# A mixer every 64 expert rows and not every 52, with the samples' mixer and finishes 0 to 5 later

## The chip, the cores and the metric

The kernel runs on one core of a Trainium2 chip. The metric is the device time of one launch in microseconds (us), taken as the median of several runs. The profile is one execution, with its own time. Engines: PE is TensorE, DVE is VectorE, ACT is ScalarE, POOL is GpSimd, which also issues the gathers, and SP is SyncE, which issues all other transfers.

## The reference

One step of a one-layer decoder over 1024 prompt positions (8 tiles of 128) and 8 sample positions, in float32, with a model width of 1024. Each position goes through three parts:

```python
x = x + mixed @ w_out            # mixed: window attention (8 heads, 2 kv heads) beside a 31-tap convolution branch
x = x + peer(rmsnorm(x, norm_ffn), peer_wq, peer_sub_keys, peer_u, peer_v)
gate = sigmoid(rmsnorm(x, norm_ple) @ w_ple_gate)
x = x + (p @ w_ple_proj) * gate
```

`peer` picks experts: for each position and each of 8 heads, two lists of 128 key scores are ranked to their best 16, the 256 sums of pairs are ranked to the best 16, and these name 16 of 16384 experts. So every position has 128 experts. For each, a row of `peer_u` is multiplied with the position's normed input, the gelu of that, times a softmax weight, scales a row of `peer_v`, and these are added up. The samples' attention runs over a cache of 128 keys, and their convolution over 30 stored states.

## The kernel before

**Expert rows set the order.** For a tile of 128 positions (one a partition) there are 128 expert rows, so 1024 for the prompt, counted by g = 128 t + j with tile t and row j. For each row one gather of 1 MB (`gather`, line 868) brings, for every position, the u and the v half of its expert (8 KB a partition) into one of 7 slots of a ring. Then VectorE makes the dot product with the normed input (`dot`, line 1611), ScalarE makes the weight from it, and for four rows of five a diagonal matrix of it (`row_weight`, lines 1107 to 1117), and PE adds the weighted v half into a PSUM bank by two products with this diagonal (`add_row`, line 2151). For every fifth row VectorE adds it (line 1623). When the v half has been used, the slot is free and GpSimd may issue the gather for seven rows on.

**Everything else is written into that loop by row number.** Each engine has its own copy of the loop and runs strictly in its program's order. At a row g it first does what is listed for that row and then the row's own work.

- A *ranking* picks the experts of the next tile while this one is worked on. It has four parts a tile, which start at the rows of `RANK_AT` (42, 64, 86, 108, plus `RANK_LATE` for the tiles 1 to 3), and steps at delays given by `DELAY` and `LAST_PART_DELAY`: query products on PE (0 to 6), a copy on ScalarE (8), key scores (10), a copy (12), then on VectorE the lists (14 and 17), the pairs (20 and 23; in the last part 30 and 33) and the naming of the experts (26 and 29; 36 and 39). Ahead of the first part the tile's result is read and normed (`rank_norm` at row 33, `normalise` at 35, both plus the lateness).
- A *mixer* makes the attention and convolution output of one prompt tile and its product with `w_out`. Tiles 0 and 1 are mixed before the loop. Mixer m (2 to 7) starts at row `MIX_AT[m]` (line 70). Counted from there: the squares of the queries at 0, scores at +3 and +6 on PE, `mix_take` at +4 and +7 and `mix_max` at +7 on VectorE, the eight exponentials on ScalarE at +9 (`mix_exp`, line 990), `mix_normalise` on VectorE at +11 (lines 1475 to 1477), transposes and copies at +12 to +15, values at +16, 16 products with `w_out` from +18 to +48, and the sum at +49. SP issues its loads (queries, keys, values, convolution columns, x) and stores the result at +50 (`store_x1`, line 621).
- The *samples' mixer* is number 8. In SP's order its loads stand at +1 (lines 764 to 769) after a wait for the store of mixer 7: the cached keys (`s_keys`, 128 partitions of 8 runs of 512 bytes), the convolution states (`s_hist`, four transfers of 128 partitions of 8 runs of 120 bytes), a bias and the cached values. ScalarE waits for states and keys at +4 (lines 1004 and 1009), VectorE uses them at +6. At +53 SP loads `w_ple_gate` over `w_out`, 4 MB.
- A *finish* makes the last part (gate and `w_ple_proj`) of tile f. Finishes 0 to 6 start at the rows of `FIN_AT`: loads at 0, transposes and squares at +4, 16 gate products from +8 to +38, the sigmoid at +41, the sum at +45 and the store at +47. All need mixer buffers and bank, so they come after the samples' mixer. The finish of tile 7 and of the samples come at the end.

SP's transfers have no row of their own: SP runs ahead in its program until a semaphore stops it. `load_xf(t + 1)`, which stands at row 12 of tile t (33 in tile 1), reads the mixed tile t + 1 back and waits for all mixer results that were issued before it.

Of the kernel before, what the change touches and what calls it, by code (L numbers as in the profile page):

```python
# [65 lines left out]
Z_AT = {use: 2 + 2 * i for i, use in enumerate(LOOP_USES[:23])}  # L66
EARLY_TAPS = 14
LN_AT = 74
MIX_EVERY = 52
MIX_AT = {m: 106 + (m - 2) * MIX_EVERY for m in range(2, NT + 1)}  # L70
FIN_AT = {0: 486, 1: 536, 2: 586, 3: 636, 4: 690, 5: 778, 6: 906}
RANK_LATE = {1: 28, 2: 10, 3: 4}

START = ((0, 1), (1, 1), (2, 2), (4, 1), (5, 2), (7, 1))
# [146 lines left out]
def hymba_step(nc, x_prompt, x_sample, keys_cols, cache_k, cache_v, state_cols, state_conv, p_cols, ps_cols, const_cols, norm_mix,  # L221
# [3 lines left out]
    with ExitStack() as ctx:  # L225
# [331 lines left out]
        def _(sp):  # L557
# [76 lines left out]
            def load_finish(f):  # L634
                if f < LAST:
                    sp.wait_ge(x2_stored, issued["x2"] * 16)
                    if f:
                        sp.wait_ge(y_stored, f * 16)
                    sp.dma_start(xg, x1[f]).then_inc(xg_in, 16)
                if f:  # L640
                    sp.wait_ge(ple_ready, f)
                sp.dma_start(pT, p_cols[f]).then_inc(p_in, 16)

            def store_y(f):
                sp.wait_ge(y_ready, order(f) + 1)
                if f == SAMPLE:
                    sp.dma_start(y_sample[:, 0, :], xf[SAMPLE % 2][0:NB, :]).then_inc(y_stored, 16)
                else:
                    sp.dma_start(y_prompt[0, f * P:(f + 1) * P, :], xg).then_inc(y_stored, 16)
# [97 lines left out]
            for t in range(NT):  # L747
                for j in range(CHOICES):
# [34 lines left out]
                    for f in range(LAST):  # L783
                        if g == FIN_AT[f]:
                            load_finish(f)
                        if g == FIN_AT[f] + 47:
                            store_y(f)
# [94 lines left out]
        def _(act):  # L882
# [244 lines left out]
            def x2_square(f, R):  # L1127
                if f == SAMPLE:
                    x = xf[SAMPLE % 2][0:R, :]
                    act.wait_ge(s_x2, 1)  # L1130
                elif f == LAST:
                    x = xf[LAST % 2]
                    act.wait_ge(x2_ready, NT)
                else:
                    x = xg
                    act.wait_ge(xg_in, (f + 1) * 16)
                if f:
                    act.wait_ge(y_ready, order(f))
                scratch = HP[:, :] if f == LAST else gate
                steps.link(nc.scalar.activation(scratch[0:R, :], x, ACT.Square, accum_out=ssq2[0:R, :]))  # L1140
                nc.scalar.activation(rms2[0:R, :], ssq2[0:R, :], ACT.Sqrt, bias=eps[0:R, :], scale=1.0 / D).then_inc(x2_rms, 1)

            def gate_sigmoid(f):
                act.wait_ge(fin_ready, f + 1)
                act.wait_ge(rstd_ready, f + 1)
                nc.scalar.activation(gate, MB[:, :], ACT.Sigmoid, scale=rstd2).then_inc(fin_copied, 1)
# [82 lines left out]
            for t in range(NT):  # L1229
                for j in range(CHOICES):  # L1230
# [80 lines left out]
                    for f in range(LAST):  # L1311
                        if g == FIN_AT[f] + 4:
                            x2_square(f, P)
                        if g == FIN_AT[f] + 41:
                            gate_sigmoid(f)
# [36 lines left out]
        def _(dve):  # L1352
# [278 lines left out]
            def finish_rstd(f, R):  # L1631
                dve.wait_ge(x2_rms, order(f) + 1)
                if order(f):
                    dve.wait_ge(fin_copied, order(f))
                nc.vector.reciprocal(rstd2[0:R, :], rms2[0:R, :]).then_inc(rstd_ready, 1)

            def finish_gain(f, R):
                bank = QB if f == SAMPLE else MB
                dve.wait_ge(x2T_ready, order(f) + 1)
                dve.wait_ge(x2_rms, order(f) + 1)  # L1640
                TT(x2T[:, :, 0:R], bank[:, :].rearrange("p (k t) -> p k t", t=P)[:, :, 0:R],  # L1641
                   norm_ple_cols.unsqueeze(2).to_broadcast([P, KD, R]), ALU.mult).then_inc(x2T_copied, 1)
# [115 lines left out]
            for t in range(NT):  # L1758
                f, q = t - 1, t + 1
                for j in range(CHOICES):  # L1760
# [70 lines left out]
                    for fin in range(LAST):  # L1831
                        if g == FIN_AT[fin] + 5:
                            finish_rstd(fin, P)
                        if g == FIN_AT[fin] + 6:
                            finish_gain(fin, P)
# [627 lines left out]
```

## Time and profile before

| | |
|---|---|
| median of 3 runs | 3208.98 us (3204.15 to 3213.11) |
| profiled execution | 3212.92 us, span 3211.2 us |
| PE busy | 2586.7 us, 81% |
| DVE busy | 2397.5 us, 75% |
| ACT busy | 1314.0 us, 41% |
| POOL busy | 1010.5 us, 31% |
| DMA moved | 1162.50 MB, mean 362 GB/s |

A busy share is the part of the span in which an engine executed something. The DMA share of a stretch is the mean over 16 DMA engines; values a little over 1 come from how packets are timed. The first dot of the loop starts at 221.9 us and the last at 3181.6 us.

### The profile page before, as it was taken

Reading aid. Unit: us, or ns where it says so; the run is one execution under the profiler, and the core shown is the slowest. Engines: PE = TensorE matmul, PEld = TensorE weight load, DVE = VectorE, ACT = ScalarE, POOL = GpSimd, SP = SyncE. Lnnn points to the kernel's source line nnn. Section 1 sums busy time; section 2 is a strip of 40 time slices with the busy share of each in tenths; the row PEclk is TensorE's granted clock in tenths of the full one; section 3 lists DMA queues with packets and bytes.
Section 4 is the critical chain, followed back from the end, with each engine's and each line's share of the span. In section 5 each row is a group of like instructions: output and inputs, shape, how many; then the busy total and the mean of one; then the engine's idle time right before and its main releaser. Section 6 shows DMA issues by size and latency. Waiting matters only on the chain.

```text
span 3211.2 us, 28086 instructions
## 1 busy us (share of the span) xinstructions
PE 2586.7 (81%) x8230; PEld 1323.7 (41%) x8230; DVE 2397.5 (75%) x5076; ACT 1314.0 (41%) x3609; POOL 1010.5 (31%) x1077
## 2 busy tenths in 40 slices
PE   7878878749697878878697779887798688778978
PEld 6544544324354434543343334433353244324422
DVE  6559969757878877887577877887788768876654
ACT  4323234633534453443343444443443344334433
POOL 1002223313333333333233333333333333333332
PEclk9889989979899999999899989999999899989999
DMA  6336778979999999899899999999999999999996
GB/s 203 135 125 239 250 301 329 335 274 384 374 421 365 422 397 420 344 384 395 342 381 420 410 420 415 407 407 422 413 419 413 413 422 420 419 399 421 374 394 254
DMA packets 187681, 1162.50 MB, mean 362 GB/s; under 512 B 26479, under 2 KB 38335, under 8 KB 54398
## 3 DMA queue, kind: packets, MB, share of 16 engines
q0 software_dynamic: 148608, 1082.20, 83.5%
q1 hardware_dynamic: 38918, 78.51, 6.8%
q8 instruction: 65, 1.06, 0.1%
q14 instruction: 90, 0.74, 0.1%
HBM read 1144.82 MB, written 17.38 MB: 362 GB/s over the span
## 4 chain that ended last, share of the span: by engine, by line
PE 35%; DMA 27%; DVE 23%; ACT 7%; issue 6%; SPq 1%; POOL 1%; ACTq 0%; POOLq 0%; DVEq 0%
DMA ring<-in_peer_uv_dram,chosen 25%; PE VA L2151 19%; DVE ring L1611 7%; PE QB L2125 4%; DVE xf L1623 3%; DVE mix L1392 2%; PE MB L2200 1%; PE VA L1917 1%; DMA out_dram<-v_rows 1%; PE MB L1917 1%; ACT mix L990 1%; DVE top_i L1542 1%; DVE ranks L1546 1%; PE MB L2033 1%; DVE best_i L1542 1%
## 5 line engine op out<-in xcount | busy, mean ns | idle before, releaser
L2151 PE MATMUL VA<-ring,diag 128*128 128x512 f32 x3276 | 1662.6, 645 | 497.2 <-ACT diag L1117 495.5
L868 POOL DMA_INDIRECT ring<-in_peer_uv_dram,chosen x1024 | 991.6, 968 | 2147.3 <-PE VA L2151 1190.9
L1611 DVE CUSTOM_DVE_ANT_0 ring<-ring,HP 128x1024 f32<-128x1024 f32 x1024 | 1231.3, 1217 | 519.2 <-DMA ring<-in_peer_uv_dram,chosen 510.8
L2151 PEld LDWEIGHTS VA<-ring,diag 128*128 128x128 f32 x3276 | 627.6, 202 | 1385.9 <-ACT diag L1117 711.9
L1107 ACT ACTIVATE dots<-dots 128x1 f32<-128x1 f32 x1024 | 206.3, 201 | 1428.7 <-DVE dots L1611 1414.1
L1117 ACT ACTIVATE diag<-ident,dots 128x128 f32<-128x128 f32 x819 | 328.9, 402 | 87.6 <-PE VA L2151 10.3
L1110 ACT ACTIVATE dots<-dots,gates 128x1 f32<-128x1 f32 x1024 | 301.5, 294 | 33.3
L1623 DVE SCALAR_TENSOR_TENSOR xf<-ring,dots,xf 128x1024 f32<-128x1024 f32 x205 | 262.4, 1280 | 6.1 <-ACT dots L1110 5.4
L2125 PEld LDWEIGHTS QB<-hT,wq_hi 128*128 128x128 f32 x1024 | 130.0, 199 | 50.2 <-issue 50.2
L2125 PE MATMUL QB<-hT,wq_hi 128*128 128x128 f32 x1024 | 129.9, 282 | 17.3 <-issue 17.3
L2125 PEld LDWEIGHTS QB<-hT,wq_lo 128*128 128x128 f32 x1024 | 127.5, 196 | 31.0 <-issue 30.9
L2200 PE MATMUL MB<-w_mix,mix 128*128 128x512 f32 x256 | 133.7, 615 | 2.9 <-DVE mix L1641 2.9
L2125 PE MATMUL QB<-hT,wq_lo 128*128 128x128 f32 x1024 | 127.4, 279 | 0.0
L1917 PE MATMUL MB<-wq_hi,w_mix 128*128 128x512 f32 (+1 forms) x288 | 103.4, 515 | 18.0 <-DVE w_mix L1368 10.1
L1392 DVE SCALAR_TENSOR_TENSOR mix<-w_mix,const_cols_sb,mix 128x768 f32<-128x768 f32 x116 | 113.6, 1013 | 0.6 <-DVE top_f L1561 0.3
L1107 ACT ACT_TABLE_LOAD x83 | 106.5, 1283 | 1.5
L2033 PE MATMUL MB<-w_mix,mix 128*128 128x512 f32 x192 | 99.6, 603 | 0.0
L1917 PEld LDWEIGHTS MB<-wq_hi,w_mix 128*128 128x128 f32 x288 | 58.3, 204 | 63.8 <-issue 38.3
L1611 DVE DVE_READ_ACCUMULATOR2_ANT dots<- 128x1 f32 x1024 | 83.8, 82 | 0.0
L1539 DVE MAX8 top<-ranks 128x8 f32<-128x128 f32 x256 | 62.8, 284 | 13.1 <-ACT ranks L1086 10.7
L2200 PEld LDWEIGHTS MB<-w_mix,mix 128*128 128x128 f32 x256 | 48.4, 199 | 53.2 <-issue 50.0
L1542 DVE FIND_INDEX8 top_i<-top,ranks 128x8 uint32<-128x128 f32 x256 | 70.0, 285 | 0.0
(344 smaller groups left out, 1966.4 us busy)
## 6 DMA issues: line engine op xcount, KB each, us to landing
ring<-in_peer_uv_dram,chosen POOLq DMA_INDIRECT x1024, 10.2
w_mix<-in_w_in_blocks_dram SPq DMA_DIRECT2D x28, 512.0 KB, 3.9
mix<-in_x_prompt_dram SPq DMA_DIRECT2D x12, 512.0 KB, 7.4
wq_lo<-in_wq_heads_dram SPq DMA_DIRECT2D x4, 1024.0 KB, 21.8
wq_hi<-in_wq_heads_dram SPq DMA_DIRECT2D x4, 1024.0 KB, 18.5
w_mix<-in_w_ple_gate_dram SPq DMA_DIRECT2D x1, 4096.0 KB, 33.7
x<-xf SPq DMA_DIRECT2D x7, 512.0 KB, 8.4
xf<-x SPq DMA_DIRECT2D x7, 512.0 KB, 8.5
```

The source lines that it names most:

```text
L868: nc.gpsimd.indirect_dma_start(rows[slot(turn)], None, peer_uv, bass.IndirectOffsetOnAxis(ap=index, axis=0)).then_inc(landed[slot(turn)], 16)
L1107: steps.link(nc.scalar.activation(dot, dot, ACT.Gelu))
L1110: nc.scalar.activation(dot, dot, ACT.Copy, scale=gates[:, t % 2, k:k + 1]).then_inc(weights_ready, 1)
L1117: nc.scalar.activation(diag[:, n % DIAGS, :], ident[:, :], ACT.Copy, scale=dot).then_inc(diag_ready, 1)
L1392: ins = nc.vector.scalar_tensor_tensor(out=out, in0=src, scalar=w, in1=out, op0=ALU.mult, op1=ALU.add)
L1542: last = nc.vector.max_index(out_i[:, m, part8], out[:, m, part8], values[:, m, :])
L1611: nc.vector.tensor_tensor_reduce(out=u_row(turn), in0=u_row(turn), in1=HP[:, :], scale=1.0, scalar=0.0, op0=ALU.mult, op1=ALU.add, accum_o ...
L1623: nc.vector.scalar_tensor_tensor(out=x, in0=v_row(turn), scalar=weight, in1=x, op0=ALU.mult, op1=ALU.add).then_inc(vd_used, 1)
L1917: last = nc.tensor.matmul(out[:, 0:width(chunk)], weights[:, k, :], hTc[:, k, :], start=(k == 0), stop=(k == KD - 1))
L2125: last = nc.tensor.matmul(QB[:, at:at + P], wq(k, m), hT[:, k, :], start=(k == 0), stop=(k == KD - 1))
L2151: last = nc.tensor.matmul(VA[:, c:c + BANK], diag[:, n % DIAGS, :], v_row(turn)[:, c:c + BANK], start=v_turn(t, k) == 0, stop=v_turn(t, k) ...
L2200: last = nc.tensor.matmul(bank[0:R, c:c + BANK], x2T[:, k, 0:R], w_mix[:, k, c:c + BANK], start=(k == 0), stop=(k == KD - 1))
```

## The change

Two lines of constants. `MIX_AT` follows from the first: mixers 2 to 7 and the samples' (8) start at rows 106, 158, 210, 262, 314, 366 and 418 before, and at 106, 170, 234, 298, 362, 426 and 490 after. The finishes 0 to 5 begin at other rows, finish 6 stays.

```diff
 LN_AT = 74
-MIX_EVERY = 52
+MIX_EVERY = 64
 MIX_AT = {m: 106 + (m - 2) * MIX_EVERY for m in range(2, NT + 1)}
-FIN_AT = {0: 486, 1: 536, 2: 586, 3: 636, 4: 690, 5: 778, 6: 906}
+FIN_AT = {0: 560, 1: 610, 2: 660, 3: 710, 4: 760, 5: 810, 6: 906}
 RANK_LATE = {1: 28, 2: 10, 3: 4}
```

## Rows read from the trace of the kernel before

**Rows 1.** The page: DMA slices, chain by engine and line, gathers to landing.

```profile
DMA  6336778979999999899899999999999999999996
...
PE 35%; DMA 27%; DVE 23%; ACT 7%; issue 6%; SPq 1%; POOL 1%; ACTq 0%; POOLq 0%; DVEq 0%
DMA ring<-in_peer_uv_dram,chosen 25%; PE VA L2151 19%; DVE ring L1611 7%; PE QB L2125 4%; DVE xf L1623 3%; DVE mix L1392 2%; PE MB L2200 1%; PE VA L1917 1%; DMA out_dram<-v_rows 1%; PE MB L1917 1%; ACT mix L990 1%; DVE top_i L1542 1%; DVE ranks L1546 1%; PE MB L2033 1%; DVE best_i L1542 1%
...
ring<-in_peer_uv_dram,chosen POOLq DMA_INDIRECT x1024, 10.2
```

**Rows 2.** Windows: busy us by engine (count), PEclk, DMA share, GB/s; starts, between, late.

```profile
823.00:884.00 61.00, 41.58 (x136) 20.74 (x135) 49.98 (x99) 34.07 (x89) 16.61 (x18) 0.83 0.90 360
968.00:1026.00 58.00, 42.05 (x167) 24.05 (x168) 51.62 (x123) 31.73 (x84) 16.27 (x18) 0.91 0.92 366
1113.00:1172.00 59.00, 45.49 (x135) 22.16 (x135) 48.45 (x105) 31.94 (x85) 18.87 (x20) 0.86 0.96 388
1253.00:1317.00 64.00, 49.23 (x194) 29.31 (x193) 54.79 (x131) 32.44 (x87) 17.04 (x19) 0.89 0.87 343
1405.00:1469.00 64.00, 46.32 (x202) 27.61 (x200) 54.29 (x123) 32.86 (x85) 17.92 (x19) 0.93 0.87 348
1550.00:1623.00 73.00, 47.42 (x193) 28.46 (x194) 35.03 (x64) 31.12 (x89) 16.85 (x18) 0.84 0.86 308
1469.00:1550.00 81.00, 64.14 (x132) 25.07 (x132) 59.06 (x107) 32.94 (x99) 31.59 (x33) 0.95 1.01 422
1712.00:1761.00 49.00, 30.96 (x102) 15.61 (x100) 30.54 (x67) 15.73 (x47) 14.17 (x15) 0.93 1.02 418
1761.00:2980.00 1219.00, 992.52 (x2929) 479.91 (x2930) 951.70 (x2016) 507.20 (x1463) 450.45 (x469) 0.93 1.01 414
```

**Rows 3.** Timeline of mixer 6 on ScalarE and GpSimd: start, us, instruction, idle before.

```profile
1283.87 1.28 ACT L990 ACT_TABLE_LOAD   x1
...
1291.19 1.28 ACT L1107 ACT_TABLE_LOAD   x1
...
1297.31 0.94 POOL L868 DMA_INDIRECT ring<-in_peer_uv_dram,chosen  x1 [8.41 <-PE VA L2151]
```

**Rows 4.** Timeline of VectorE: ends of a lists, pairs, naming step; a normalise.

```profile
1267.11 0.48 DVE L1539 MAX8 top<-ranks 128x8 f32<-128x128 f32 x2
...
1270.11 0.18 DVE L1561 CAST top_f<-top_i 128x32 f32<-128x32 uint32 x1
...
1278.47 0.42 DVE L1569 TENSOR_TENSOR ranks<-top 128x256 f32<-128x256 f32 x1
...
1281.57 1.22 DVE L1611 CUSTOM_DVE_ANT_0 ring<-ring,HP 128x1024 f32<-128x1024 f32 x1
...
1432.27 0.17 DVE L1586 TENSOR_SCALAR part_i<-best_i 128x32 uint32<-128x32 uint32 x1
...
1434.20 0.69 DVE L1591 TENSOR_REDUCE second_key<-ranks 128x32 f32<-128x512 f32 x1
...
1435.55 1.21 DVE L1611 CUSTOM_DVE_ANT_0 ring<-ring,HP 128x1024 f32<-128x1024 f32 x1
...
1551.17 1.28 DVE L1532 SCALAR_TENSOR_TENSOR hq<-xf,small,gain 128x1024 f32<-128x1024 f32 x1
```

**Rows 5.** Timeline of SP's issues and ScalarE at the samples' mixer.

```profile
1541.10 0.32 SPq L621 DMA_DIRECT2D x<-mix  x1
1548.77 0.59 SPq L764 DMA_DIRECT2D mix<-in_keys_cols_dram  x1
...
1578.87 0.26 ACT L1005 ACTIVATE mix<-s_small 128x32 f32<-128x32 f32 x1 [18.88 <-DMA mix<-in_state_cols_dram]
```

**Rows 6.** DMA queues, packets, MB, share: 1553 to 1557, then 1573 to 1577.

```profile
q0 software_dynamic: 202, 1.52, 92.9%
q1 hardware_dynamic: 204, 0.10, 9.1%
...
q1 hardware_dynamic: 2639, 0.31, 53.7%
```

## The prediction, made before the change was run

> **What bounds the kernel now.** I read four views in this order. The page's chain of waits names no single engine: PE, DMA and DVE share it, and its largest line is the gathers of expert rows into the ring [rows 1]. The slices say which of them is the floor: from the eleventh of 40 on the DMA engines are at nine tenths or more, but for a few at eight [rows 1]. So I put the DMA share beside the program's stages, stretch by stage [rows 2]. Between two mixers it is 1.01 at 422 GB/s, through the late stretch with all seven finishes 1.01 at 414 GB/s, and in the 4 MB gate load after the samples' mixer 1.02. From mixer 3 to the last tile it falls below 1 only at the start of each mixer, about 20 expert rows long. The bytes are the same before and after, so while the queue is otherwise full a microsecond in which the DMA engines idle is a microsecond of time, and the sum can be made in idle DMA time: (1 - share) x length of the six stretches is 6.1, 4.6, 2.4, 8.3 and 8.3 us for mixers 3 to 7 and 10.2 us for the samples' mixer, 39.9 us together [rows 2]. Mixer 2 stays at row 106 and is left out.
>
> Why they idle, in mixer 6 and 7: ScalarE runs the eight exponentials of a mixer in one piece, from the table load at 1283.87 to the next one at 1291.19 and 1.28 us more, 8.6 us in which no row gets its weight; PE then frees no ring slot, and GpSimd waits 8.41 us before its next gather [rows 3]. VectorE waits for these exponentials before its normalising step, and ahead of that it may be held by the ranking of the next tile's experts, which stands first in the same row [rows 4].
>
> **The change part by part.** Mixer m moves from row 106 + 52(m-2) to 106 + 64(m-2). Number of instructions, bytes and order inside a mixer stay. A tile has 128 rows, so what changes is the row of the tile on which a mixer starts: before 30, 82, 6, 58, 110 for mixers 3 to 7 and 34 for the samples; after 42, 106, 42, 106, 42 and 106. With the ranking's own rows (42, 64, 86, 108 plus a delay, plus 10, 4 and 0 for the tiles 2, 3 and 4) this says which ranking steps fall on VectorE into rows +2 to +11 of a mixer, between its first score and its normalising.
>
> Their prices [rows 4]: a lists step from 1267.11 to 1270.29, 3.2 us; a pairs step from 1278.47 to 1281.57 (the next dot), 3.1; the first naming step, the same five operations as 1432.27 to 1434.89, 2.6; the second with the gates, 1432.27 to 1435.55, 3.2; a normalise 1.28, with its reciprocal 1.4.
>
> Before: mixer 5 has no such step and idles 2.4 us. Mixer 3 has two pairs steps (6.2 us of VectorE) and idles 6.1; mixer 4 two lists (6.4) and 4.6; mixer 6 two lists and two pairs (12.6) and 8.3; mixer 7 a pairs and both namings (8.9) and 8.3. So 2.4 us plus half of the VectorE time gives 5.5, 5.6, 2.4, 8.7 and 6.9, 29.1 against the measured 29.7. I use that rule; its ends are a weight of nothing (every mixer at the mean, 5.9) and of one.
>
> After: mixer 3 meets the two namings of tile 1 at +2 and +5 and the normalise of tile 2 at +3: 7.2 us, so 6.0. Mixer 4 meets lists at +4 and +7 and pairs at +10: 9.5 us, 7.2. Mixer 5 meets only PE's query products (+4 to +10) and no VectorE step: 2.4. Mixer 6 meets pairs at +4 and +7 and a naming at +10: 8.8 us, 6.8. Mixer 7, queries at 0 to +6 and nothing on VectorE: 2.4. Sum 24.8 against 29.7: 4.9 us less.
>
> **The samples' mixer.** Its loads are issued by SP right after the store of mixer 7's result (store at 1541.10, loads from 1548.77 [rows 5]), and ScalarE needs the state at its row +4: it waits 18.88 us, to 1578.87. Now 12 rows more lie between store and need, 31 us at 2.6 us a row (469 gathers in 1219 us [rows 2]). That looks like the end of the wait. It is not, by the rows of the queues: the keys' load is 1024 runs of 512 bytes and the state 4096 runs of 120 bytes, and while gathers are in flight SP's queue gets one packet for each packet of the gathers, 204 against 202 in 4 us [rows 6], 51 a microsecond. Only when the gathers dry up does it move 2639 in 4 us, 660 a microsecond. The keys alone took the 24 us to 1573, and the state went in the dry stretch after it, which is the stall. In 31 us more, 31 x 51 = 1580 of the 4096 state runs go earlier; the other 2516 take 3.8 us in the dry stretch and not 6.2, so the stall ends 2.4 us sooner. The 1580 cost 0.537 x 4 x 16 / 2639 = 13 ns of one DMA engine each, 1.3 us of all 16, now in busy time. Net 1.1 us gained. The bounds are nothing and the whole idle above mixer 5's, 10.2 - 2.4 = 7.8 us; the packet rows are nearest, and I take 1.1.
>
> The Trainium skill (DMA: Bandwidth & Descriptors, "Queues, rings and completion order") says otherwise: a DMA engine drains a whole packet, typically some 9 to 17 descriptors, from one ring before it switches. By it the 120-byte runs would go many at a turn, the state would be there before row +4, and the stall would be gone; that is the second case below. This case's rows speak against it, 204 to 202, though what they show is mostly the 512-byte runs.
>
> **Moves that I cost at nothing.** SP's order: a mixer's loads and stores (some 1.8 MB) pass the reloads of tiles 3 and 4 at rows 268 and 396; each of these waits for the results stored so far, now one fewer, and each result that it reads was stored over 45 rows earlier. SP then stands longer on the state loads, with nothing behind them but the samples' own until the store at row 516. GpSimd's queue holds gathers alone and its order stays. Finishes 0 to 4 go back by 74 rows at first and 70 at last, 5 by 32: the late stretch with seven of them at seven places of a tile holds a share of 1.01, so they hide behind the gathers and do so elsewhere; a finish that met no cover would cost at most what the plain mixer does, 2.4 us, six of them 14. Finish 0 needs the gate weights 30 rows after their load is issued, before it was 28. No wait is added: what was 3 rows between the end of a mixer and the next one's first product is now 15, but no share under 1 was there to win.
>
> Sum: 4.9 + 1.1 = 6.0 us less. The profiled execution took 3212.92 us (span 3211.2 and 1.7 around it), so 3206.9 of that; it lies 3.9 over the median of 3208.98, from which the forecast is 3203. What a measurement of this kernel can tell from no change is about 0.3%, 9.6 us.
>
> **The rivals.** (1) The state lands in time: the samples' mixer falls to 2.4, 7.8 us less, with the 4.9 of the others 12.7, so 3196; if the steps at +2 to +5 of mixer 3 cost nothing either, 3193. For it: 31 us of lead for a stall of 19, and that few of the 204 were 120-byte runs. Against it: 204 to 202. Chance 0.25. The Trainium skill, in the section of DMA: Bandwidth & Descriptors named above, would have it so. (2) Slower: three mixers now start at row 106, and in mixers 4 and 6 a lists or a pairs step falls into the very row +7 of the last score and the maximum. There VectorE makes no dot for over 7 us, and 8.6 us of exponentials follow; before no step lay in that row. The ring holds 7 rows, 18.2 us, of which a gather is 10.2 in flight [rows 1], so 8.0 us is the cover, and from there on each microsecond of ranking is paid in full: 9.6, 11.9 and 11.2 us in mixers 3, 4 and 6, with 2.4 twice 37.5 against 29.7, and 5.8 more for the namings at +6 and +9 in the samples' mixer: 13.6 us, 3223. For it: mixer 7 lies over the rule by 1.4. Against it: mixer 6 had 12.6 us of ranking and paid half. Chance 0.13. (3) The place in the tile does not matter, each mixer costs the mean of 5.9 and the samples' stall its 10.2: nothing changes, 3209. Mixer 5 against mixer 6 speaks against it. Chance 0.12.
>
> **How the numbers follow.** The forecast has the remaining 0.50, with its own range of 3196 to 3212. Faster by over 0.3% (under 3199.4) are rival 1 and the lower end of the forecast: 0.29. Slower (over 3218.6) is rival 2 and a little of an unpaid finish: 0.14. The rest, 0.57, is within 0.3%. The range reaches from rival 1 to near rival 2: 3191 to 3219.
>
> **What would show it.** Right: idle DMA time at mixers 5 and 7 near 2.4 us, at 4 and 6 near 7; ScalarE still waiting over 12 us for the state, with one packet of SP's queue for each of the gathers' before; shares of 1.0 at all finishes. Wrong: a wait for the state under 5 us (rival 1); a share under 0.8 over the starts at row 106, with GpSimd waiting over 10 us for a freed slot (rival 2); mixers 5 and 7 as dear as 4 and 6 (rival 3).

## The result, and the profile after

| | before | after |
|---|---|---|
| median in the same session | 3213.92 us (10 runs, 3204.15 to 3230.42) | 3232.02 us (10 runs, 3220.26 to 3242.29) |
| profiled execution, span | 3212.92, 3211.2 us | 3228.65, 3226.9 us |

The ratio is 1.0045, 95% interval [1.003, 1.0061]; it goes by the means of the ten runs each, and the medians lie 18.1 us apart. By the ratio that is 14.5 us more, where 6.0 less were forecast; 3232 lies above the range of 3191 to 3219.

The page of after, the lines that answer to [rows 1]:

```profile
DMA  6336788979999999999999999999999999999996
...
DMA ring<-in_peer_uv_dram,chosen 25%; PE VA L2151 17%; DVE ring L1611 8%; PE QB L2125 4%; DVE xf L1623 3%; DVE mix L1392 2%; PE VA L1917 1%; PE MB L2200 1%; DMA out_dram<-v_rows 1%; PE MB L1917 1%; SPq L766 1%; ACT mix L990 1%; DVE best_i L1542 1%; DVE top_i L1542 1%; DVE ranks L1546 1%
```

The bound is the same, and the bytes are (1162.50 MB). New among the chain's largest lines is SP's line 766, the issue of the samples' states: 39.3 us in the chain's longer pieces, where before has 25.5. The slices are too coarse for 14 us; the windows over the starts of the mixers 3 to 7 and the samples', in the lengths of [rows 2] but for 1 us at mixer 3, then the stretch between mixer 7 and the samples', then two places in the late stretch (busy us by engine, granted clock, DMA share, GB/s):

```profile
859.00:919.00 60.00, 47.99 (x175) 28.61 (x176) 42.71 (x78) 34.35 (x86) 16.81 (x17) 0.83 0.85 326
1038.00:1096.00 58.00, 43.48 (x172) 25.26 (x171) 50.67 (x122) 30.77 (x79) 17.33 (x18) 0.89 0.88 345
1218.00:1277.00 59.00, 50.51 (x213) 30.52 (x212) 41.01 (x80) 31.68 (x87) 18.92 (x20) 0.91 0.91 363
1392.00:1456.00 64.00, 54.53 (x211) 32.11 (x210) 53.72 (x128) 30.85 (x87) 18.21 (x20) 0.87 0.89 350
1570.00:1634.00 64.00, 53.91 (x207) 30.99 (x208) 50.27 (x111) 32.29 (x92) 20.87 (x22) 0.92 0.92 367
1743.00:1816.00 73.00, 52.89 (x187) 31.14 (x187) 51.95 (x128) 34.25 (x94) 17.86 (x19) 0.79 0.82 308
1634.00:1743.00 109.00, 93.25 (x308) 47.60 (x306) 93.75 (x226) 41.44 (x128) 40.57 (x43) 0.95 1.02 419
...
2192.00:2230.00 38.00, 27.53 (x49) 10.85 (x48) 31.11 (x65) 16.85 (x42) 11.68 (x13) 0.78 0.93 379
2582.00:2620.00 38.00, 27.92 (x73) 12.58 (x72) 22.56 (x33) 17.35 (x44) 11.00 (x12) 0.91 0.92 365
```

(1 - share) x length, as in the prediction: 9.0, 7.0, 5.3, 7.0, 5.1 and 13.1 us, together 46.5 where before had 39.9 and the forecast wanted some 34. And two finishes, 1 and 4 (the last two lines), now stand in stretches below 1: 2.7 and 3.0 us. That is 12.3 us of new idle DMA time against 15.7 us between the two profiled executions.

For many kernels side by side I use a finer count of the same thing: windows of 3 us whose share is below 0.95, (1 - share) x 3 added up, over 26 rows for a mixer and 50 for a finish. One execution's count moves by some us: the changed kernel, run twice, gave 57.5 and 63.4 over rows 158 to 960.

| kernel | mixers 3 to 7, samples' | finishes 0 to 5 | rows 158 to 960 | ratio to before |
|---|---|---|---|---|
| before | 6.7, 5.9, 2.9, 9.4, 8.4, 11.0 | 2.4 | 48.3 | 1 |
| after | 9.9, 7.5, 5.7, 7.4, 5.8, 13.0 | 7.0 | 57.5 | 1.0045 |
| after, again | 13.3, 8.2, 5.8, 8.0, 6.2, 13.9 | 7.2 | 63.4 | 1.0047 |
| finishes only | 9.0, 6.8, 3.1, 9.9, 7.8, 10.4 | 7.7 | 56.9 | 1.003 |
| samples' mixer and finishes | 7.1, 6.3, 2.7, 10.2, 8.6, 7.5 | 5.4 | 48.4 | 1.0004 |
| other finish rows | 10.3, 8.1, 6.3, 7.6, 6.5, 11.0 | 1.5 | 53.3 | 1.001 |
| ranking later | 11.3, 7.7, 2.4, 5.9, 5.6, 10.4 | 4.9 | 49.7 | 1.0006 |
| two finishes on the norm | 13.4, 7.4, 5.1, 7.9, 5.9, 10.8 | 6.8 | 58.3 | (one execution) |
| old mixers, late samples' | 7.2, 5.0, 2.6, 8.8, 9.7, 8.2 | 2.6 | 45.9 | 0.996 |
| mixer 3 later | 4.9, 8.4, 4.1, 8.3, 3.9, 10.4 | 6.1 | 46.4 | (one execution) |
| the same, timed | 4.4, 7.1, 5.4, 7.9, 4.0, 11.8 | 8.0 | 51.9 | 0.9987 |
| clear of the ranking | 5.3, 9.0, 4.3, 6.8, 4.0, 10.8 | 1.1 | 42.0 | 0.9969 |

Time and idle DMA time go together through the table: a straight line through the ten ratios gives an estimated 1.3 us of time for 1 us of idle, and "old mixers, late samples'" and "the same, timed" are 6 to 7 us quicker than it. The same work on the same rows differs too: the samples' mixer of after, with the same steps beside it, has 13.0, 13.9, 11.0 (other finish rows) and 10.8 (two finishes on the norm).

### The profile page after: what moved, and what is told of

Same layout as the page of the kernel before. It is cut to its first block, busy times and chain, and to the rows that moved or that the text cites. A ratio compares the mean times of both kernels' runs of the same rounds, so it can differ in the third digit from the quotient of the medians.

```text
span 3226.9 us, 28080 instructions
## 1 busy us (share of the span) xinstructions
PE 2613.3 (81%) x8230; PEld 1333.8 (41%) x8230; DVE 2399.0 (74%) x5076; ACT 1308.2 (41%) x3605; POOL 1013.6 (31%) x1077
## 2 busy tenths in 40 slices
DMA packets 187682, 1162.50 MB, mean 360 GB/s; under 512 B 26480, under 2 KB 38336, under 8 KB 54399
## 4 chain that ended last, share of the span: by engine, by line
PE 33%; DMA 27%; DVE 23%; ACT 8%; issue 6%; SPq 1%; POOL 1%; ACTq 0%; POOLq 0%; DVEq 0%
DMA ring<-in_peer_uv_dram,chosen 25%; PE VA L2151 17%; DVE ring L1611 8%; PE QB L2125 4%; DVE xf L1623 3%; DVE mix L1392 2%; PE VA L1917 1%; PE MB L2200 1%; DMA out_dram<-v_rows 1%; PE MB L1917 1%; SPq L766 1%; ACT mix L990 1%; DVE best_i L1542 1%; DVE top_i L1542 1%; DVE ranks L1546 1%
## 5 line engine op out<-in xcount | busy, mean ns | idle before, releaser
L2151 PE MATMUL VA<-ring,diag 128*128 128x512 f32 x3276 | 1682.8, 652 | 478.5 <-ACT diag L1117 475.9
L2151 PEld LDWEIGHTS VA<-ring,diag 128*128 128x128 f32 x3276 | 635.0, 205 | 1376.1 <-ACT diag L1117 699.7
L1917 PE MATMUL MB<-wq_hi,w_mix 128*128 128x512 f32 (+1 forms) x288 | 104.5, 520 | 18.2 <-DVE w_mix L1368 10.3
L1917 PEld LDWEIGHTS MB<-wq_hi,w_mix 128*128 128x128 f32 x288 | 58.6, 205 | 64.8 <-issue 39.3
```

The source lines that it names most:

```text
L1917: last = nc.tensor.matmul(out[:, 0:width(chunk)], weights[:, k, :], hTc[:, k, :], start=(k == 0), stop=(k == KD - 1))
L2151: last = nc.tensor.matmul(VA[:, c:c + BANK], diag[:, n % DIAGS, :], v_row(turn)[:, c:c + BANK], start=v_turn(t, k) == 0, stop=v_turn(t, k) ...
```

## The experiments

The theory after the result: a mixer or a finish idles the DMA by the ranking's steps that stand in its rows, on whichever engine, and the change put some of them together. The rivals: each part has its own price wherever it stands, or the samples' transfers are what is paid.

**The finishes alone.** The pitch back to 52, the finishes as changed:

```diff
-MIX_EVERY = 64
+MIX_EVERY = 52
```

> The mixers stay at every 52 rows as before; only finishes 0 to 5 stand at the changed kernel's rows. Theory A (the loss is in two places: in the profile of the changed kernel the starts of mixers 3 to 7 and the samples' idle the DMA 51 us against 46, and two finishes, at rows 654 and 804, idle it some 5 us that the kernel before does not have): this one is 0.15 to 0.25% slower than before (5 to 8 us), with idle DMA time of 4 to 7 us between rows 548 and 886 against 2. Rival B (only the mixers' places count, the finishes hide anywhere): within 0.1% of before, idle there under 3 us.

Measured: 3224.45 us (12 runs) beside 3215.69, ratio 1.003 [1.0013, 1.0047], and 7.7 us of idle DMA time at the finishes: theory A, each a little over what it said; rival B is outside the interval. What was costed at nothing is two thirds of the loss (by the interval, about a third to all of it). The groups of the finish's first sum on VectorE, in before and in after (busy, mean ns, then idle before it with its releaser), say who is waited for:

```profile
L1646 DVE TENSOR_TENSOR mix<-mix,MB 128x1024 f32<-128x1024 f32 x7 | 8.5, 1219 | 6.9 <-PE MB L2163 6.9
```

```profile
L1646 DVE TENSOR_TENSOR mix<-mix,MB 128x1024 f32<-128x1024 f32 x7 | 8.5, 1220 | 11.0 <-PE MB L2163 11.0
```

In after, 5.81 of these 11.0 us fall in finish 4 and 4.09 in finish 1. Finish 4 first. The timeline of after on ScalarE there (start, us, instruction):

```profile
2588.89 1.28 ACT L1146 ACT_TABLE_LOAD   x1
...
2591.20 1.05 ACT L1069 ACTIVATE hq<-xf 128x1024 f32<-128x1024 f32 x1
...
2592.36 1.28 ACT L1070 ACT_TABLE_LOAD   x1
...
2593.96 1.28 ACT L1107 ACT_TABLE_LOAD   x1
2595.26 0.20 ACT L1107 ACTIVATE dots<-dots 128x1 f32<-128x1 f32 x1
```

and on VectorE:

```profile
2603.56 1.22 DVE L1646 TENSOR_TENSOR mix<-mix,MB 128x1024 f32<-128x1024 f32 x1 [5.81 <-PE MB L2163]
```

and the windows of after (columns as before):

```profile
2592.00:2596.00 4.00, 0.00 (x0) 0.00 (x0) 2.77 (x5) 3.82 (x8) 0.94 (x1) 1.00 1.01 422
2596.00:2600.00 4.00, 3.66 (x5) 1.53 (x6) 1.75 (x4) 2.36 (x9) 0.19 (x1) 0.62 1.01 422
...
2604.00:2608.00 4.00, 3.76 (x15) 1.89 (x13) 3.97 (x5) 0.66 (x3) 1.41 (x1) 1.00 0.47 189
```

Finish 4 begins at 760, so its sigmoid (+41) is at row 801, and that is row 33 of tile 6, where `rank_norm` stands. ScalarE does both in one piece, with three table loads: 6.4 us without a row's weight. PE has nothing to do in the four us from 2592, makes up the rows' products at a granted clock of 0.62 after that, and is late with the eight products for the finish's sum, for which VectorE stands 5.81 us without a dot. The gathers in flight cover that until 2600; over 2604 to 2608 the DMA share is 0.47.

Finish 1 (610) has its sum at row 655, between the last pairs step of the ranking of tile 5's experts (653), its exponential (655) and its naming. Windows of 4 us there, of after:

```profile
2198.00:2202.00 4.00, 0.16 (x1) 0.16 (x1) 3.51 (x7) 3.80 (x8) 0.88 (x1) 0.50 1.02 424
2202.00:2206.00 4.00, 4.00 (x5) 1.69 (x6) 3.86 (x10) 1.35 (x5) 0.16 (x2) 0.50 1.01 422
2206.00:2210.00 4.00, 4.00 (x8) 1.62 (x7) 0.24 (x2) 3.71 (x7) 0.83 (x1) 0.77 1.00 403
2210.00:2214.00 4.00, 4.00 (x11) 1.78 (x10) 3.63 (x5) 0.15 (x2) 1.48 (x2) 1.00 0.37 153
```

and PE's timeline:

```profile
2201.84 3.78 PE L2151 MATMUL VA<-ring,diag 128*128 128x512 f32 x4 [6.53 <-ACT diag L1117]
2205.41 4.81 PE L2163 MATMUL MB<-mix,dist 128*128 128x512 f32 x8
```

The columns read as a chain: VectorE is busy with pairs and ScalarE with the sigmoid, PE waits 6.53 us for a weight, comes back at a granted clock of 0.50, its products take longer for that, and VectorE, busy 0.24 us of the next four, waits for them. The gathers in flight cover it until 2210 and then no more.

**Other rows for the finishes**, in the changed kernel:

```diff
-FIN_AT = {0: 560, 1: 610, 2: 660, 3: 710, 4: 760, 5: 810, 6: 906}
+FIN_AT = {0: 562, 1: 614, 2: 664, 3: 714, 4: 764, 5: 818, 6: 906}
```

> The changed kernel with its finishes at rows 562, 614, 664, 714, 764, 818 and 906, that is on the rows of a tile (50, 102, 24, 74, 124, 50, 10) on which the kernel before had them. Theory A: some 5 us faster than the changed kernel, ratio to before near 1.003, and no finish with its sum waiting over 2.5 us for the product on PE. Rival B: as the changed kernel, 1.0045.

Measured: 3222.31 us, ratio 1.001 [0.9988, 1.0031]: more was won back than the 5 us of theory A, whose 1.003 the interval just holds; rival B's 1.0045 lies outside. The same two stretches:

```profile
2192.00:2230.00 38.00, 29.52 (x59) 11.55 (x57) 32.88 (x63) 16.75 (x46) 14.47 (x15) 0.91 1.01 420
2582.00:2620.00 38.00, 32.23 (x115) 16.86 (x113) 25.05 (x37) 20.55 (x51) 14.51 (x15) 1.00 1.00 409
```

Two to eight rows later the finishes are nearly free again: 1.5 us of idle time instead of 7.0. So a finish has no price of its own; its row has. And not every step of a ranking beside it costs: at 614 finish 1 still has a pairs step at +39, the ranking's exponential at +41 and the namings at +42 and +45, and idles 0.0 us.

**The samples' mixer late, pitch 52**, finishes as changed:

```diff
-MIX_EVERY = 64
+MIX_EVERY = 52
 MIX_AT = {m: 106 + (m - 2) * MIX_EVERY for m in range(2, NT + 1)}
+MIX_AT[NT] = 490
```

> Mixers 2 to 7 stay at every 52 rows, the samples' mixer stands at row 490 and the finishes as in the changed kernel. The samples' loads are then issued at row 417 and have 77 rows, some 200 us, before they are needed; at one packet for each packet of the gathers (51 to 56 a us) the 5120 runs take 95 us, so the wait for the state is gone. Theory A: wait for the state under 1 us, idle DMA time at the samples' start 5 to 7 us and not 13.5 (what is left is two lists steps at its rows +16 and +19), mixers 3 to 7 as before (35 us), the finishes 5 us more than before: together the ratio is 0.999 to 1.001. Rival B (finishes hide): 0.997 to 0.998. Rival D (the samples' stall is not a matter of the lead): a wait of 15 to 19 us stays, ratio 1.002.

Measured: 3215.54 us, ratio 1.0004 [0.9984, 1.0023]; its loads are issued as early as before, and the need is 72 rows later. SP's issues in this kernel (lines are one higher):

```profile
1549.49 0.59 SPq L765 DMA_DIRECT2D mix<-in_keys_cols_dram  x1
1550.13 58.37 SPq L767 DMA_DIRECT2D mix<-in_state_cols_dram  x4
```

Beside the gathers the four state transfers hold SP for 58 us, and ScalarE no longer waits for the state at all, so rival D falls; the mixer's idle time is 7.5 us, a little over theory A's 5 to 7, instead of 10.4 with the finishes alone. The whole ratio differs from that run's by 0.26%, some 8 us, but the intervals overlap, and 3 us of idle time are all that is seen at the place itself.

**The changed kernel a second time**, with no edit, for the spread:

> The changed kernel once more, as a measure of how far times and idle DMA stretches differ between executions: ratio 1.003 to 1.006; idle DMA time at the starts of mixers 3 to 7 and the samples' 48 to 54 us, and of the finishes 5 to 8, if what its first profile shows belongs to the kernel and not to that execution.

Measured: 3229.6 us (9 runs), ratio 1.0047 [1.0026, 1.0068], so the loss stands. The idle time came out at 55.4 us for the mixers, a little over the 48 to 54, and 7.2 for the finishes.

**The ranking moved from the mixers**, in the changed kernel:

```diff
-RANK_LATE = {1: 28, 2: 10, 3: 4}
+RANK_LATE = {1: 28, 2: 10, 3: 28, 4: 28, 5: 8, 7: 4}
```

> The changed kernel's mixers and finishes, with the ranking of tiles 3 and 4 later by 24 and 28 rows, of tile 5 by 8 and of tile 7 by 4; read place by place against the changed kernel's two profiles. Theory A (a mixer or a finish idles the DMA where the ranking's steps stand on the same rows): mixers 5 and 7, which start at row 42 of a tile and then have no ranking beside them, fall from 5.7 to 6.2 us of idle to about 3, what mixer 5 had in the kernel before; the finish whose sigmoid stood on the row of tile 7's rank_norm (row 801) no longer idles, 0 to 1 us and not 3.2 to 3.9; the one at rows 651 to 655, from which tile 5's naming and exponentials do not move (it is tile 6's ranking that runs there from row 673), keeps some 1 to 3 us unless the last part of the ranking of tile 5, now 8 rows later, leaves its rows. Rival E (what idles there is the mixer's and the finish's own chain, wherever it stands): mixers 5 and 7 stay near 6, the finish at row 801 stays near 3.5. Mixer 6 and the samples' mixer meet other steps than before and may go either way by 3 us each, so the time may lie anywhere from 1.001 to 1.006.

Measured: 3219.45 us, ratio 1.0006 [0.9985, 1.0027], just under the 1.001 to 1.006 expected. The finishes stand where they stood, and finish 4, with the norm now at +45, falls from 3.2 us of idle time to 1.0, finish 1 from 2.9 to 0.5; finish 5, with a lists step at +40 and +43 now, rises from 0.2 to 2.6. Then the mixers. What after does in mixer 5, on PE:

```profile
1230.87 2.31 PE L2125 MATMUL QB<-hT,wq_lo 128*128 128x128 f32 x16
...
1234.74 1.95 PE L2125 MATMUL QB<-hT,wq_lo 128*128 128x128 f32 x16
1236.62 1.99 PE L1983 MATMUL MB<-mix 64*128 64x256 f32 x8
```

on VectorE:

```profile
1234.14 0.08 DVE L1611 DVE_READ_ACCUMULATOR2_ANT dots<- 128x1 f32 x1
1237.79 1.74 DVE L1461 SCALAR_TENSOR_TENSOR mix<-dist,stat,MB 128x256 f32<-128x256 f32 x4 [3.56 <-PE MB L1983]
1239.56 2.29 DVE L1467 TENSOR_REDUCE stat<-mix 128x8 f32<-128x2048 f32 x1
...
1242.63 1.21 DVE L1611 CUSTOM_DVE_ANT_0 ring<-ring,HP 128x1024 f32<-128x1024 f32 x1
```

The ranking's query products, 2 us each, stand ahead of the mixer's second score products. VectorE has no ranking step here, but it waits 3.56 us for these scores, and between the end of one dot at 1234.2 and the next at 1242.63 it makes none; the eight exponentials follow. The idle time comes behind them:

```profile
1254.00:1263.00 9.00, 7.74 (x20) 3.92 (x21) 7.57 (x12) 5.72 (x20) 1.87 (x2) 0.73 0.37 114
1263.00:1275.00 12.00, 12.00 (x65) 7.76 (x64) 8.31 (x25) 5.59 (x17) 4.54 (x5) 1.00 1.00 396
```

So it is over before the ranking's lists at mixer 5's +18 (1269.91), which this run moves away with the products: they are not what mixer 5 pays for. With tile 3's ranking 24 rows later the start of mixer 5 reads:

```profile
1213.00:1272.00 59.00, 46.46 (x143) 22.93 (x144) 40.69 (x67) 35.43 (x94) 19.08 (x20) 0.86 0.97 391
1560.00:1624.00 64.00, 49.77 (x150) 23.73 (x149) 47.86 (x84) 38.29 (x98) 21.91 (x23) 0.87 0.92 355
```

Share 0.97 instead of 0.91, and the wait of 3.56 us is gone. Mixer 7, the second line, stayed at 0.92, against my expectation: the last part of a ranking that is 28 rows late ends in the next tile, its pairs and namings at rows 38 to 47, on mixer 7's own.

**Two finishes on the norm**, in the changed kernel: finishes 1 and 3 put where their sigmoid falls on row 33 of a tile, one execution.

```diff
-FIN_AT = {0: 560, 1: 610, 2: 660, 3: 710, 4: 760, 5: 810, 6: 906}
+FIN_AT = {0: 562, 1: 632, 2: 682, 3: 760, 4: 809, 5: 857, 6: 906}
```

> The changed kernel with finishes at 562, 632, 682, 760, 809, 857 and 906: two of them, 632 and 760, have their sigmoid (+41) on row 33 of a tile, where rank_norm stands. Theory A: idle DMA time of 2.5 to 4 us at each of rows 673 to 680 and 801 to 808 and under 1 us at every other finish. Rival E: no place differs from the others by more than 1.5 us.

Measured: 3222.71 us. The group of the sum:

```profile
L1646 DVE TENSOR_TENSOR mix<-mix,MB 128x1024 f32<-128x1024 f32 x7 | 8.5, 1221 | 21.0 <-PE MB L2163 21.0
```

The wait for PE doubles against after, but the idle time is 1.9 us at finish 1 and 3.2 at finish 3, and 0.8 at finish 4, which has left that row. So row 33 costs whatever finish stands on it, about 2 to 3 us (the 1.9 is under theory A's 2.5), and the wait itself is mostly covered. As a time one execution says little.

**The old mixers with the late samples' mixer and the good finish rows:**

```diff
-MIX_AT = {m: 106 + (m - 2) * MIX_EVERY for m in range(2, NT + 1)}
-FIN_AT = {0: 486, 1: 536, 2: 586, 3: 636, 4: 690, 5: 778, 6: 906}
+MIX_AT = {m: 106 + (m - 2) * MIX_EVERY if m < NT else 490 for m in range(2, NT + 1)}
+FIN_AT = {0: 562, 1: 614, 2: 664, 3: 714, 4: 764, 5: 818, 6: 906}
```

> Mixers 2 to 7 as before the change, the samples' mixer at row 490 and the finishes at 562, 614, 664, 714, 764, 818 and 906: what the runs so far say is good on each side. Theory A: the samples' gain of 0.26% (e3 against e1) without the finishes' loss: ratio 0.996 to 0.9985, faster than both kernels; idle DMA time 42 us at the mixers and under 2 at the finishes. If gains do not add up (rival F, the time that one place gives back is lost at the next): 0.999 to 1.001.

Measured: 3208.1 us (12 runs) beside 3219.98, ratio 0.996 [0.9938, 0.9981]: faster than both kernels, as theory A has it, with 2.6 us at the finishes and not under 2. Against the run with the other finish rows only mixers 3 to 7 differ, so their new rows cost about 0.5% (each ratio is to its own runs of before; the intervals are just apart).

**Mixer 3 later and mixer 7 cleared.** Is it the pitch that is dear, or the rows? In the changed kernel:

```diff
-MIX_AT = {m: 106 + (m - 2) * MIX_EVERY for m in range(2, NT + 1)}
+MIX_AT = {m: 180 if m == 3 else 106 + (m - 2) * MIX_EVERY for m in range(2, NT + 1)}
-RANK_LATE = {1: 28, 2: 10, 3: 4}
+RANK_LATE = {1: 28, 2: 10, 3: 4, 4: 28}
```

> The changed kernel with mixer 3 begun at row 180 instead of 170 and with the ranking of tile 4's experts issued 28 rows late instead of 0, so that mixer 3 has only the query products of a ranking in its first rows and mixer 7 (row 42 of tile 3) has no step of one. Theory A, a mixer's idle time comes from the ranking steps that stand in its first rows, whichever engine they are on: the idle DMA time of mixer 3's first 26 rows falls from 9.9 to 13.3 us to between 5 and 6.5 us, that of mixer 7 from 5.7 to 6.2 us to between 2.4 and 3.2 us, mixer 5, untouched, stays near 5.8 us, and the time falls by 5 to 10 us, to between 3219 and 3225 us beside 3216 of before. Theory E, a mixer's idle time is that of its own chain and of the tile that it belongs to: mixer 3 stays at 9 us or more, mixer 7 near 6 us, and the time stays at 3229 to 3232 us.

Measured: 3205.13 us in one execution. In after, VectorE waits for a statistic of mixer 3 behind the norm of the ranking on ScalarE:

```profile
869.70 0.17 DVE L1450 TENSOR_TENSOR stat<-stat 128x8 f32<-128x8 f32 x1 [3.40 <-ACT stat L964]
```

In the new kernel this wait is 0.2 us (the two namings and the normalise have left these rows with the norm, so its share alone is not shown), and the starts of mixers 3, 5 and 7 read:

```profile
878.00:938.00 60.00, 51.20 (x201) 29.73 (x200) 45.56 (x103) 30.88 (x87) 18.88 (x20) 0.89 0.93 374
1206.00:1265.00 59.00, 50.22 (x213) 30.36 (x214) 41.43 (x80) 31.76 (x87) 18.66 (x20) 0.94 0.94 377
1555.00:1619.00 64.00, 51.57 (x154) 25.05 (x155) 44.06 (x71) 37.14 (x99) 23.28 (x23) 0.89 0.95 385
```

Mixer 3 is at 4.9 us, as theory A has it. Mixer 7 fell to 3.9, not as far as theory A's 2.4 to 3.2, and the untouched mixer 5 to 4.1, so the spread of one place is over 1 us. The time of one execution was too good, as the same kernel timed shows:

> The kernel with mixer 3 at row 180 and tile 4's ranking 28 rows late again, now timed against before. Theory A: its idle DMA time of rows 158 to 960 was 46.4 us beside 48.3 of before and 57.5 of the changed kernel, so a ratio of 0.997 to 1.001 and not the 1.0045 of the changed kernel. Theory P: 1.003 or more.

Measured: 3216.47 us (10 runs) beside 3219.39, ratio 0.9987 [0.9971, 1.0003]: theory A's range, although the idle time is 51.9 us this time and not the 46.4 from which the range was made.

**Mixers 3, 5 and 7 and the finishes moved together**, still with the pitch of 64 but for mixer 3:

```diff
-RANK_LATE = {1: 28, 2: 10, 3: 4, 4: 28}
+RANK_LATE = {1: 28, 2: 10, 3: 20, 4: 28}
-FIN_AT = {0: 560, 1: 610, 2: 660, 3: 710, 4: 760, 5: 810, 6: 906}
+FIN_AT = {0: 562, 1: 614, 2: 664, 3: 714, 4: 764, 5: 818, 6: 906}
```

> The kernel with mixer 3 at row 180 and tile 4's ranking 28 rows late, and with tile 3's ranking 20 rows late instead of 4 and the finishes 0 to 5 at 562, 614, 664, 714, 764 and 818, so that mixers 3, 5 and 7 and the finishes all stand clear of a ranking's VectorE steps while the pitch of 64 stays. Theory A (idle time comes from steps that stand in the same rows): mixer 5 from 4.1 to 2.4 us of idle DMA time, the finishes 0 to 5 from 6.1 to between 1.5 and 3 us, rows 158 to 960 from 46.4 to about 41 us, and a ratio to before of 0.993 to 0.997. Theory P (the pitch of 64 is dear in itself, and the run before it was quick by its spread): a ratio of 1.000 or more.

Measured: 3207.3 us (10 runs) beside 3219.39, ratio 0.9969 [0.9948, 0.9989]. Its mixer 5, its samples' mixer and the stretch of finishes 0 to 4 and most of 5:

```profile
1210.00:1269.00 59.00, 47.83 (x165) 25.18 (x165) 41.77 (x67) 35.26 (x93) 20.94 (x21) 0.86 0.94 378
1727.00:1800.00 73.00, 53.11 (x190) 30.62 (x190) 52.37 (x127) 33.30 (x93) 17.75 (x19) 0.79 0.86 321
1945.00:2787.00 842.00, 711.16 (x2126) 348.64 (x2125) 680.63 (x1494) 360.00 (x1023) 312.61 (x324) 0.94 1.01 415
```

The pitch of 64 is not dear in itself; theory P falls. The finishes idle 1.1 us, less than expected. Other than the expectation says, they are not clear of the ranking's VectorE steps: their rows are those of "other finish rows", with the same steps beside finish 1. Mixer 5 missed its 2.4 us (4.3), although it waits for no score: 20 rows late, the norm of the ranking stands at its row +11, where 28 put it at +19; that this is why is argued, not shown.

## Why the prediction was wrong

- **Two steps failed, by about as much.** Forecast were 6.0 us less, measured 14.5 more, 20.5 us apart. The finishes are 9.6 of these by the run with them alone, and 11.2 by moving them in the changed kernel (1.0045 to 1.001). The mixers with the samples' mixer are the rest: 3.2 to 4.9 us more where 6.0 less were forecast.
- **The first, the finishes at nothing.** "They hide behind the gathers and do so elsewhere" was read off seven good places. Alone they cost 0.3% (9.6 us), of which 5.3 us show as idle DMA time (7.7 against 2.4), all but a little at finishes 1 and 4. The bound of 2.4 us for one that meets no cover was passed as well (2.7 and 3.0). I did not list the ranking's steps for their rows as I did for the mixers', nor ScalarE's: the sigmoid on `rank_norm`'s row, the sum between pairs, exponential and naming.
- **The second, a rule for the mixers that counted VectorE alone.** Mixers 5 and 7 were to stand at 2.4 us and stand at 5.3 and 5.1: the query products at +4 to +10 and 0 to +6, named in the prediction and priced at zero, delay the scores on PE (VectorE waits 3.56 and 2.20 us for them, and neither wait is there where the ranking is moved). Mixer 3 was 9.0 for 6.0; there the norm on ScalarE holds back its statistic by 3.40 us. Mixers 4 and 6 were forecast at 7.2 and 6.8 and measured 7.0 and 7.0; for mixer 6 that is in part luck, since it has query products at +6 to +12 and the ranking's exponential at +9, which the rule leaves out. The sum is 33.4 us, not 24.8.
- **The samples' mixer: the transfer right, the rest not.** The keys are issued at 1712.84 and the need comes at 1754.41, a lead of 41.6 us for 11.2 before, as worked out. The wait was forecast to end 2.4 us sooner and is 4.0 shorter, 14.87 for 18.88 [rows 5]. That the sign and the mechanism held is shown; the size was under by 1.6. SP and ScalarE in after:

```profile
1712.84 0.59 SPq L764 DMA_DIRECT2D mix<-in_keys_cols_dram  x1
1713.48 51.47 SPq L766 DMA_DIRECT2D mix<-in_state_cols_dram  x4
...
1769.28 0.26 ACT L1005 ACTIVATE mix<-s_small 128x32 f32<-128x32 f32 x1 [14.87 <-DMA mix<-in_state_cols_dram]
```

  But its idle time came out at 13.1 us for 10.2. It has two pieces, here of before and then of after:

```profile
1574.00:1598.00 24.00, 17.30 (x74) 11.25 (x75) 11.72 (x22) 8.94 (x27) 4.68 (x5) 0.73 0.62 182
1603.00:1624.00 21.00, 17.70 (x71) 10.42 (x71) 12.57 (x22) 15.09 (x44) 5.62 (x6) 0.92 0.90 317
...
1765.00:1780.00 15.00, 9.21 (x43) 6.90 (x43) 10.05 (x19) 7.51 (x21) 2.88 (x3) 0.69 0.55 159
1795.00:1820.00 25.00, 22.11 (x49) 9.90 (x48) 19.13 (x54) 12.31 (x39) 7.55 (x8) 0.66 0.77 286
```

  The piece behind the wait fell from 9.1 to 6.8 us, and the later one rose from 2.1 to 5.8. The forecast priced none of the ranking's steps there; the lists of the next ranking stand at +16 and +19 (1800.23 and 1808.08, 3.2 us each, as priced in [rows 4]), and VectorE waits 3.98 us at 1797.41 for ScalarE's exponentials of the convolution. Neither is shown to be the cause. In the finer count this later piece, from row +12 on, is 6.2 and 6.9 us in the two runs of the changed kernel, but 3.2 and 4.2 in the two others with the same steps on the same rows; in the four kernels with tile 4's ranking 28 rows late, which takes the lists away and puts other steps there, it is 3.6 to 4.9, with the wait of 3.98 us as before. So even the rise is within what one place differs by.
- **One packet for one, right.** The queues of after from 1736 to 1740 (packets, MB, share), now with 120-byte runs in flight:

```profile
q0 software_dynamic: 225, 1.63, 97.9%
q1 hardware_dynamic: 226, 0.03, 5.0%
```

  Of the 226, 201 have 120 bytes. With [rows 6] it is one rate for both sizes, and the doubt left in the prediction, that its rows were mostly 512-byte runs, is gone. The Trainium skill (DMA: Bandwidth & Descriptors, "Queues, rings and completion order") has a whole packet of some 9 to 17 descriptors drained before the turn passes. Equal counts over 4 us do not refute that: equal turns of any length give them, and the prediction's step from this rule to many small runs for each gathered row took the gathers' turns as short, which the rule does not say. A finer count goes further: in each of the 15 windows of 1 us from 1740 the trace has 48 to 61 runs of 120 bytes beside 47 to 53 gathered rows, some three of each for one of the 16 engines. Turns of 9 or more would hardly come out so even, so the trace speaks for short turns; the order on a single engine is not in the profile.
- **The rivals.** Rival 1 fell with that: 14.87 us of wait, not under 5. Its price was off as well: with no wait at all the samples' mixer still idles 7.5 and 8.2 us (samples' mixer late, old mixers), not 2.4. Rival 2 had the sign (3223), and 9.6 us for mixer 3 was near its 9.0, but it put the price on mixers 4 and 6, 11.9 and 11.2 us, which paid 7.0. Of its signs GpSimd's wait showed there, 10.53 and 10.40 us, but mixer 7 of before has 10.52; the shares at row 106 were 0.88, 0.89 and 0.82, not under 0.8. Rival 3's sign, mixers 5 and 7 nearly as dear as 4 and 6, showed, but its reason, that the place does not matter, is refuted by mixer 5 (5.7 to 2.4), mixer 3 (9.9 to 4.9) and the finishes (7.0 to 1.5), where they or the ranking moved without a change of work.
- **What stays open.** The places named give 12.3 of 15.7 us between the two profiled executions. The rest is within what one execution differs from another. That a place's price comes from what stands in its rows is shown by moving it; which of the steps that moved together has which share is read from waits and is not shown by a run for each.

## What to carry to other kernels

Where side work is written into a loop of in-order engines, list for each row what every engine has there, PE and ScalarE as well as the busiest one, and for every piece that moves, not only for those that looked dear before. A share of 1 over places that were chosen says nothing about places that were not. When work must be moved, move it by a few rows first: two to eight rows here won back 5.5 of the 7.0 us that the finishes idled.

## What the runs showed of the hardware

- Small runs beside a saturating gather were served one for one at both sizes seen: 226 against 225 packets with 120 bytes, 204 against 202 with 512 [rows 6]. The keys and states are 5120 runs, by that rate an estimated 91 us; so a lead of 41.6 us left a wait of 14.9, and the lead of some 200 us (loads from 1549.49) left none.
- A wait of PE was paid twice here. In finish 1 of after, behind 6.53 us with no product, it came back at a granted clock of 0.50 of full speed (1.2 of 2.4 GHz), in the windows from 2198 to 2206, and was at 1.00 again from 2210. The four row products there took 3.78 us, 0.95 each, where this line's mean in the profile of after is 0.65; in finish 4, behind 4.50 us with none, they took 3.20 at a clock of 0.62.
